# Moving a width-3 convolution wholly onto VectorE in a fused attention, short-convolution and feed-forward layer

**Profiler page.** The page is one execution under the profiler, slowest core; times in us unless marked ns, Lnnn a source line. Parts: engine busy times, 40 slices in busy tenths (PEclk is TensorE's granted clock), DMA queues, the critical chain, the costliest instruction groups (busy, mean ns, idle before and its releaser), DMA issues.

```text
span 3195.6 us, 53682 instructions; the slowest of 8 cores (3174.8 to 3195.6 us)
## 1 busy us (share of the span) xinstructions
PE 3086.9 (97%) x18688; PEld 1504.9 (47%) x18688; DVE 1541.7 (48%) x2301; ACT 966.1 (30%) x1277; POOL 1150.7 (36%) x791
## 2 busy tenths in 40 slices
PE   7999999999898879999999999999999999999998
PEld 3445555555455534444444444444444444444443
DVE  2236667676677844344444443343434443434333
ACT  1126677777676611111111111111111111111110
POOL 1302232233255634343442443434424334244230
PEclk9999999999999989999999999999999999999999
DMA  9798787777787763543544435435344354343531
GB/s 191 132 217 193 168 188 175 193 198 191 175 209 186 187 180 99 182 140 109 173 124 145 146 96 182 144 113 165 116 161 138 104 173 145 114 164 108 175 110 68
DMA packets 364181, 493.28 MB, mean 154 GB/s; under 512 B 174224, under 2 KB 288912, under 8 KB 361488
## 3 DMA queue, kind: packets, MB, share of 16 engines
q1 hardware_dynamic: 228224, 355.81, 35.8%
q0 software_dynamic: 53088, 81.33, 13.6%
q10 hardware_dynamic: 82608, 52.71, 6.8%
HBM read 433.19 MB, written 99.61 MB: 167 GB/s over the span
## 4 chain that ended last, share of the span: by engine, by line
PE 89%; DMA 4%; ACT 2%; DVE 2%; issue 2%; SPq 1%; POOL 0%; ACTq 0%; DVEq 0%; POOLq 0%; another core or an unknown queue 0%
PE ps L887 38%; PE ps L899 19%; PE ps L931 13%; PE ps L860 7%; PE ps L989 5%; PE ps L927 3%; PE ps L959 3%; DMA a_Vt<-vs 2%; DMA a_win<-w_in 1%; ACT a_PT L1100 1%; ACT a_acc L1108 1%; DVE a_acc L1353 0%; SPq L1577 0%; PE ps L847 0%; DMA a_st<-w_o 0%
## 5 line engine op out<-in xcount | busy, mean ns | idle before, releaser
L931 PE MATMUL ps<-a_xT,a_win 128*128 128x512 bf16 x2624 | 609.0, 382 | 29.0 <-ACT a_xT L1037 15.5
L887 PE MATMUL ps<-c_x1T,a_win 128*128 128x512 bf16 (+1 forms) x2816 | 620.4, 377 | 0.0
L887 PE MATMUL ps<-c_x1T,c_wr 128*128 128x512 bf16 (+1 forms) x2784 | 613.8, 377 | 0.0
L1031 ACT ACTIVATE c_sg<-ps 128x512 f32<-128x512 f32 x352 | 210.0, 597 | 1251.8 <-PE ps L887 1251.4
L1225 DVE TENSOR_TENSOR c_hTlo<-ps,c_sg 128x512 bf16<-128x512 f32 x320 | 221.1, 691 | 738.1 <-PE ps L887 726.1
L1100 ACT ACTIVATE a_PT<-ps 128x1024 bf16<-128x1024 f32 x384 | 387.3, 1023 | 134.2 <-PE ps L959 118.9
L887 PEld LDWEIGHTS ps<-c_x1T,a_win 128*128 128x128 bf16 x2816 | 273.6, 98 | 326.8
L887 PEld LDWEIGHTS ps<-c_x1T,c_wr 128*128 128x128 bf16 x2784 | 270.6, 98 | 323.0
L931 PEld LDWEIGHTS ps<-a_xT,a_win 128*128 128x128 bf16 x2624 | 251.8, 98 | 314.0 <-issue 45.8
L1343 DVE TENSOR_TENSOR a_PT<-a_PT,a_et 128x1024 bf16<-128x1024 bf16 x384 | 315.4, 835 | 163.8 <-ACT a_PT L1100 160.9
L1427 POOL TENSOR_TENSOR c_sc<-c_sc,mhalf 128x1 f32<-128x1 f32 x128 | 78.9, 616 | 831.5 <-DVE c_sc L1142 830.9
(11 more groups left out here) (123 smaller groups left out, 2870.4 us busy)
## 6 DMA issues: line engine op xcount, KB each, us to landing
a_win<-wgu SPq DMA_DIRECT2D x176, 512.0 KB, 3.6
c_wr<-wgu SPq DMA_DIRECT2D x174, 512.0 KB, 3.7
a_Vt<-vs SPq DMA_DIRECT2D x256, 192.0 KB, 4.1
yo<-c_ob POOLq DMA_DIRECT2D x63, 512.0 KB, 3.8
a_xT<-xt POOLq DMA_DIRECT2D x23, 1026.0 KB, 14.7
a_Kp<-ks ACTq DMA_DIRECT2D x16, 1024.0 KB, 10.1
a_Vt<-vs SPq DMA_DIRECT2D x64, 240.0 KB, 7.1
vs<-a_vst SPq DMA_DIRECT2D x72, 192.0 KB, 8.9
```

What stands on the lines that cost most here:

```text
L887: mm = e.matmul(pp[u][:, g, cols], lhsT=wr[wr_slot(gi)][:, g, k, :], rhs=x1T[:, k, cols], start=k == 0, stop=k == 7, skip_group_check=True)
L931: mm = e.matmul(bank(b)[:, 0:4 if i < 0 else 512], lhsT=win[:, cb, k, j * 128:(j + 1) * 128], rhs=rhs, start=k == 0, stop=k == 7, skip_gro ...
L1031: e.activation(out=sg[f % 2][:], in_=pp[u][:, 0, :], func=AF.Silu).then_inc(s_sg, 1)
```

**Timings so far.**

| what | value |
|---|---|
| time, median of 3 runs | 3201.75 us (3194.91 to 3273.34) |
| profiled execution: its time, its span | 3197.16 us, 3195.6 us |
| spans of the 8 cores | 3174.8 to 3195.6 us |
| TensorE busy | 3086.9 us, 97% |
| VectorE busy | 1541.7 us, 48% |
| ScalarE busy | 966.1 us, 30% |
| GpSimd busy | 1150.7 us, 36% |
| ScalarE copies of gate_b (L1057) | 64, median 597 ns |
| GpSimd first tap (L1474), 64 | 77.9 us, mean 1217 ns |
| GpSimd product with gate_b (L1490), 64 | 98.0 us, mean 1532 ns |

**Task.**

```python
p = x @ w_in                       # columns: q | k | v | u | gate_b | gate_c, 512 each
attn = _mixed_dilated_attention(q, k, v)
# short convolution, depthwise, width 3, centred:
h = gate_c * u
c = conv_w[0] * h[t-1] + conv_w[1] * h[t] + conv_w[2] * h[t+1]
conv = gate_b * c
mix = concat([_rmsnorm(attn, g_attn), _rmsnorm(conv, g_conv)]) @ w_o
x = _layernorm(ALPHA * x + mix, ln1_g, ln1_b)
ffn = (silu(x @ w_gate) * (x @ w_up)) @ w_down
x = _layernorm(ALPHA * x + ffn, ln2_g, ln2_b)
```

**Modification.** GpSimd's part of the convolution (two taps, their sum, the product with gate_b) is taken out, and so is ScalarE's copy of gate_b. VectorE makes the first tap with a tensor_scalar into `ct`, adds the two others with one scalar_tensor_tensor each, and the eviction of gate_b is now VectorE's product of the PSUM bank with `ct`, written as bf16 straight into `yst`. The three operations on `ct` stand in program order right behind the eviction of u; before, GpSimd's stood one product later and the third tap two more. There are three `ct` buffers in place of two, six `yst` buffers in place of three, and the store of `yst` comes two products after the eviction and not six. The buffers `gbp` and `t0` are gone. The attention and everything after the projections are as before, but for one wait on the stores of `yst` that comes a tile earlier.

```diff
...
 CFG = (1, 4, 16)
 HQ = 2048
-NXT, NST, NPT, NV, NYST = 3, 6, 5, 4, 3
+NXT, NST, NPT, NV, NYST = 3, 6, 5, 4, 6
 NB = NOWN // 512
 NX1, NX2 = 7, 3
...
 NSEQ = len(XSEQ)
 SHARED = {(0, 8): (1, 0), (0, 9): (1, 1), (1, 2): (0, 10), (1, 3): (0, 11)}
-YLATE = 6
+YLATE = 2
 UNITS = [(c, h, hp) for c in range(2) for h in range(2) for hp in range(4)]
 NG = len(UNITS) * 24
...
                     self.defer(1, "vm", p)
             elif kind == "u":
-                self.defer(1, "conv", i, j)
+                self.tl.append(("conv", i, j))
             elif kind == "gb":
-                self.defer(3, "ym", p)
                 self.defer(YLATE, "sty", p)
         elif item[0] == "vm":
             self.defer(1, "stvm", item[1])
-        elif item[0] == "conv":
-            self.defer(2, "cvd", *item[1:])
 
     def product(self, kind, c, n, j, i):
...
                     nst += 1
             else:
-                self.ev_eng[p] = "D" if kind in ("u", "uE") else "A"
+                self.ev_eng[p] = "A" if kind in ("gc", "gcE") else "D"
         self.evA = tally(p for p in evacs if self.ev_eng[p] == "A")
         self.evD = tally(p for p in evacs if self.ev_eng[p] == "D")
...
     hedge = a("hedge", [128, 4, 4], F32)
     hkeep = a("hkeep", [128, 4, 2], F32)
-    ct = ar("ct", 2, [512], F32)
-    gbp = ar("gbp", 2, [512], F32)
-    t0 = a("t0", [128, 512], F32)
+    ct = ar("ct", 3, [512], F32)
     yst = ar("yst", NYST, [512], BF16)
     et = a("et", [128, 3 * 4, 512], BF16)
...
                             w.wait_ge(s_evD, P1.evD[P1.u_list[g - 2]])
                         e.activation(out=gcs[g % 2][:, 0:nt], in_=bank(b)[:, 0:nt], func=AF.Copy).then_inc(s_evA, 1)
-                    elif kind == "gb":
-                        k = P1.gb_use[p]
-                        if k >= 2:
-                            w.wait_ge(s_ym, k - 1)
-                        e.activation(out=byr(gbp[k % 2]), in_=res(bank(b)), func=AF.Copy).then_inc(s_evA, 1)
                     elif kind == "v":
                         if P1.v_use[p]:
...
                     w.wait_ge(s_prod, len(prods))
                     w.wait_ge(s_evA, len(P1.evA))
-                    w.wait_ge(s_ym, n_ym)
                 elif t[0] == "sq" and t[1] == 0:
                     w.wait_ge(s_y2, 16)
...
                     if tb == 1:
                         w.wait_ge(s_ats, 16 * len(UNITS))
+                    if tb * 4 + tt >= 3:
                         for i in range(NYST):
                             w.wait_ge(s_yst[i], 16 * len([1 for s, u in P1.y_slot.values() if s == i]))
...
                     hs, ph = k % 2, 1 - k % 2
                     if k >= 2:
-                        w.wait_ge(s_cd, P1.cv[P1.ctiles[k - 2], 3])
+                        w.wait_ge(s_cv, 3 * P1.cv[P1.ctiles[k - 2], 3])
                     if k == 0:
                         w.wait_ge(s_x0a, 16)
...
                         else:
                             e.tensor_tensor(out=hedge[:, j, :], in0=bank(b)[:, 0:4], in1=gcs[g % 2][:, 0:4], op=ALU.mult).then_inc(s_evD, 1)
+                    elif kind == "gb":
+                        s, use = P1.y_slot[p]
+                        k = P1.gb_use[p]
+                        if use:
+                            w.wait_ge(s_yst[s], 16 * use)
+                        w.wait_ge(s_cv, 3 * (k + 1))
+                        e.tensor_tensor(out=byr(yst[s]), in0=res(bank(b)), in1=res(ct[k % 3]), op=ALU.mult).then_inc(s_evD, 1)
                     elif kind == "v":
                         if P1.v_use[p]:
...
                         else:
                             e.tensor_copy(out=st[s], in_=bank(b)).then_inc(s_evD, 1)
-                elif t[0] == "cvd":
+                elif t[0] == "conv":
                     i, j = t[1:]
-                    n = P1.cv[i, j]
-                    c = ct[(n - 1) % 2]
+                    h, n = hb[P1.ctile[i] % 2], P1.cv[i, j] - 1
+                    c, k = ct[n % 3], 3 * n
+                    cw = lambda q: cwt[:, 3 * j + q:3 * j + q + 1]
                     w.wait_ge(s_const["cw"], 16)
-                    w.wait_ge(s_cv, 3 * n)
-                    e.scalar_tensor_tensor(out=c, in0=hb[P1.ctile[i] % 2][:, j, 2:514], scalar=cwt[:, 3 * j + 2:3 * j + 3], in1=c, op0=ALU.mult, op1=ALU.add).then_inc(s_cd, 1)
+                    w.wait_ge(s_hbg, P1.ctile[i] + 1)
+                    w.wait_ge(s_evD, P1.evD[P1.u_of[j, i]])
+                    if n >= 3:
+                        w.wait_ge(s_evD, P1.evD[gb_list[n - 3]])
+                    e.tensor_scalar(out=c, in0=h[:, j, 1:513], scalar1=cw(1), scalar2=None, op0=ALU.mult).then_inc(s_cv, 1)
+                    w.wait_ge(s_cv, k + 1)
+                    e.scalar_tensor_tensor(out=c, in0=h[:, j, 0:512], scalar=cw(0), in1=c, op0=ALU.mult, op1=ALU.add).then_inc(s_cv, 1)
+                    w.wait_ge(s_cv, k + 2)
+                    e.scalar_tensor_tensor(out=c, in0=h[:, j, 2:514], scalar=cw(2), in1=c, op0=ALU.mult, op1=ALU.add).then_inc(s_cv, 1)
                 elif t[0] == "vm":
                     p = t[1]
...
                 elif t[0] == "wguc":
                     e.dma_start(out=wgu[t[1]].rearrange("p (g n) -> p g n", g=4), in_=w_gu_d[t[1]].rearrange("g p n -> p g n")).then_inc(s_wguc[t[1] % 4], 16)
-                elif t[0] == "conv":
-                    i, j = t[1:]
-                    h, n = hb[P1.ctile[i] % 2], P1.cv[i, j] - 1
-                    c, k = ct[n % 2], 3 * n
-                    cw = lambda q: cwt[:, 3 * j + q:3 * j + q + 1]
-                    w.wait_ge(s_const["cw"], 16)
-                    w.wait_ge(s_hbg, P1.ctile[i] + 1)
-                    w.wait_ge(s_evD, P1.evD[P1.u_of[j, i]])
-                    if n >= 2:
-                        w.wait_ge(s_ym, n - 1)
-                    e.tensor_scalar(out=c, in0=h[:, j, 1:513], scalar1=cw(1), scalar2=0.0, op0=ALU.mult, op1=ALU.add).then_inc(s_cv, 1)
-                    if k:
-                        w.wait_ge(s_cv, k)
-                    e.tensor_scalar(out=t0[:], in0=h[:, j, 0:512], scalar1=cw(0), scalar2=0.0, op0=ALU.mult, op1=ALU.add).then_inc(s_cv, 1)
-                    w.wait_ge(s_cv, k + 2)
-                    e.tensor_tensor(out=c, in0=c, in1=t0[:], op=ALU.add).then_inc(s_cv, 1)
-                elif t[0] == "ym":
-                    p = t[1]
-                    kind, c, n, j, i, b = prods[p]
-                    s, use = P1.y_slot[p]
-                    k = P1.gb_use[p]
-                    g, cv = gbp[k % 2], ct[k % 2]
-                    if use:
-                        w.wait_ge(s_yst[s], 16 * use)
-                    w.wait_ge(*ev_sem(p))
-                    w.wait_ge(s_cd, k + 1)
-                    e.tensor_tensor(out=byr(yst[s]), in0=byr(g), in1=res(cv), op=ALU.mult).then_inc(s_ym, 1)
             for t in P2.tl:
                 tokens(t)
 
```

More of the change, by code:

```diff
@@ L713, in build_nc @@
     g_list = list(P1.g_use)
+    gb_list = list(P1.gb_use)
     edge_u = [p for p in P1.u_list if prods[p][0] == "uE"][-1]
@@ L719, in build_nc @@
     st_no = tally(P2.st_list)
-    n_ym = len(P1.gb_use)
     s_const = {k: sem("in_" + k) for k in ("vld", "cw", "gc", "et", "lnp1", "lnp2")}
@@ L755, in build_nc @@
     s_cv = sem("conv_op_done")
-    s_ym = sem("y_op_done")
     s_keep = sem("h_kept")
-    s_cd = sem("conv_third_added")
     s_wos = sem("wo_scaled")
@@ L1092, in _ @@
                     g0 = c * 4096 + (n - 2) * 512
-                    w.wait_ge(s_ym, P1.gb_use[p] + 1)
+                    w.wait_ge(s_evD, P1.evD[p])
                     e.dma_start(out=ys[j, :, g0:g0 + 512], in_=yst[s]).then_inc(s_yst[s], 16)
```

**Estimate beforehand.** TensorE was taken to bound the kernel; about half of 18 us of its waits (11.6 and 6.3 us) would be won, 9 us off 3,202, giving 3,193 us, between 3,174 and 3,218.

**After the run.** The edit cost 0.68% of the run time.

The kernel became slower: 3220.42 us (median of 4 runs, 3219.16 to 3262.9) against 3200.79 us of the kernel before, timed beside it. The ratio is 1.0068, with a 95% interval of 1.0053 to 1.0083, or some 20 us. In some executions the cores of a die showed a lower granted clock and took longer (one of the four of each kernel here, 3262.9 and 3273.34 us); the ratios leave these out, the medians of this paragraph do not.

What follows compares the result with a forecast made beforehand.

Steps and rivals of the forecast that it cites:

- the price of the work on VectorE: Projection stage: three more VectorE operations, about 1.9 us for each of 64 units, 42 us more in the dense stretch.
- what the table product gives back: Dense stretch: 83 VectorE table products, averaging 1.015 us, 0.69 where GpSimd is quiet, may give back 27 us.
- The sum of 182: Dense stretch, 880 to 1,095 us: VectorE would go from 167 to about 182 us busy of 215.
- gate_b's product out of PSUM: Projection stage, on VectorE: the gate_b product was priced like the u product, at 0.681 us.
- VectorE at 85%, so TensorE is still the limit: Dense stretch: VectorE at about 182 of 215 us, 85%, would leave TensorE as the limit.
- the list of waits that the change could touch: TensorE's waits behind the exponentials, 11.6 us, and behind the u product, 6.3 us; about half would be won, 9 us.
- the place: The change acts only in the projection stage, before about 1,100 us, most densely between 880 and 1,095 us.
- the case for a slower kernel: Taps' run delays table products and gate_b's eviction: 1.2 us a unit gives 3,270 us, 0.3 about 3,210; over 2% slower: 0.03.

**Why the prediction was wrong.**

**The outcome and its cause.** The prediction was 3,193 us, a gain of 9 us; the kernel lost some 20 us (ratio 1.0068, 1.0053 to 1.0083). The main cause is the time that the added taps take on VectorE while TensorE runs the attention between the projections. With two of the three taps left out (1.5 us of VectorE a unit, 96 us in all) and the rest of the change kept, the time was that of the kernel before: ratio 0.9996 (0.9982 to 1.0011). Within that stage, on the six cores whose matmul records are complete, TensorE's idle time went from 47.5 to 58.8 us and its busy time from 814.6 to 817.9 us. The largest part of the idle time is one wait: TensorE's second attention product waits for VectorE to add the last block out of the only PSUM accumulator, 7.5 us in 3 waits before, 20.1 us in 19 waits after on the slowest cores, since the addition often stands behind u's eviction and three taps. Part of the added busy time is the clock's: behind one such wait of 2.08 us TensorE's granted clock was at its lower level (0.50, 1.2 GHz) for 3.4 us, and 12 projection matmuls took 4.45 us in place of 2.77; over the stage it was there for 24.4 us before and 29.4 us after, on the mean of the eight cores.

**Right: the price of the work on VectorE.** About 1.9 us a unit was forecast, less what the table product gives back, and a VectorE that is busy for 182 us of the dense 215 us. It was 180.5 of 214. The multiply-adds took 0.75 us, the first tap, put at 0.4 to 0.7 us, took 0.49, and the table product fell to 0.69 us with GpSimd silent. That the sum of 182 was met is partly luck: gate_b's product took 0.33 us more than priced, some 8 us there, but the attention's normalisation, which the sum left out, gave 5 us back (from 861 to 683 ns, 28 of them) and the table product 3 us more than the 27 that were forecast. The Trainium skill, "SBUF — State Buffer", section "SBUF: two separate sides", says that VectorE and GpSimd share one port pair under an exclusive lock, also where a VectorE operation has two inputs in SBUF and GpSimd reads SBUF. The trace agrees: over the whole stage the table product, whose inputs both lie in SBUF, took 835 ns on average before, 688 ns after, and 762 ns where GpSimd got gate_b's product back.

**Mis-sized: gate_b's product out of PSUM**, priced like u's product at 0.68 us, took 1.02 us. It did not matter for the time: with gate_b back on ScalarE and GpSimd the ratio was 1.0058 (1.0038 to 1.0078), the same loss. Most of what this would have freed on VectorE went back into slower operations, of the table product above all: 64 operations of 1.0 us fewer, but only 13.5 us less of busy time.

**Failed: "VectorE at 85%, so TensorE is still the limit".** This step took the share of a busy engine for the test of whether its work is on the path. VectorE is busy for 75% of the stage after the change and for 70% before, and idles a quarter of it; nevertheless its operations delay TensorE, in pieces of about 1 us. It works in program order, and TensorE has little to go on with meanwhile: one accumulator, and two banks for the projections. The Trainium skill, "PSUM — Partial Sum Buffer", section "Engine vs sequencer instructions", says that VectorE's queue is strictly first in, first out. The timeline agrees: a block ready at 725.7 us was added at 729.70 us, behind four operations of the convolution, and TensorE idled for 2.08 us.

**Failed: the list of waits that the change could touch.** It had the waits on the exponentials (11.6 us) and on u's product (6.3 us), of which half was to be won. They came to 10.0 and 5.1 us on the slowest core, 2.8 us less and not 9. The wait on the accumulation, 7.5 us in the same view, was left out, and it was the one that grew. Of its 7.5 us, 6.3 were a single wait near the end of the stage, at 1,100 us, so most additions waited for nothing; their distance from a wait was not to be seen in that sum.

**Failed: the place.** The forecast was worked out where the convolution is densest, from 880 us. That stretch did not get longer (215 and 214 us). Of the loss, 7.8 us arose before 442 us and 10.8 us between 700 and 804 us, in tiles in which key, value and query products run beside the convolution.

**Half right: the case for a slower kernel.** The forecast named the taps' run in program order ahead of table products and gate_b's eviction, and 3,210 us at a cost of 0.3 us for each of 56 units. The run was the right suspect; what waited behind it was the addition out of the accumulator. In time it was about 0.35 us a unit. The forecast's two sums here start from different times: 3,270 us (at 1.2 us a unit) is counted from 3,202, the kernel before, and 3,210 from the forecast gain, 3,193. Counted from 3,202, 0.3 us a unit gives 3,219 us, which is what was measured and 1 us outside the range, whose top was 3,218 us.

**Order or amount.** That only the place ahead of the addition costs was tested and is wrong. With the taps issued one at a time, the wait on the accumulation fell from 20.1 to 8.6 us, but that on gate_b's bank rose from 2.9 to 17.5 us, and the ratio was 1.0047 (1.0009 to 1.0085). All waits of TensorE on VectorE together were 35.0 us, against 32.3 with the taps in one run and 19.8 before the change (means over the cores). With one tap, and the other two's work put behind each addition, the ratio was 1.0114 (1.0098 to 1.0131): against the kernel with one tap, the same 96 us of VectorE cost about 23 us in the run and about 38 us there. Some 10 us of the latter are not waits: TensorE's busy time in the stage was 823.8 us, against 813.5 with one tap. Most of this can be the clock's, as the granted clock was at the lower level for 41.4 us, against 25.7. So every place that was tried costs, and the places differ.

**What stays open.** How much the best order would save, and whether VectorE's work is all that costs: the kernel with spread taps and gate_b back on ScalarE and GpSimd took 3208.9 and 3211.8 us in one comparison, and 1.0086 (1.0071 to 1.0101) of the kernel before in another, with nearly equal waits on VectorE (22.1 and 23.2 us) and longer ones on the loads of V (10.5 and 13.9 us). What lengthens those loads was not tried. On the mean of the cores other waits than those on the accumulation and on gate_b's bank moved too, by 1 to 3 us each, up and down.

**What to carry to other kernels.**

An engine that works in order and clears buffers of which there are one or two can cost the bounding engine time at 70 to 75% busy. Before work is moved onto it, list every wait of the bounding engine on it, the short ones too, and see for each what would stand ahead of its releaser in program order; a free 25% is no slack if the operation that is wanted comes behind 2.7 us of others. To know whether order or amount is to blame, leave part of the work out, and then put the same work back in another place: here the first took the whole loss away, and the second brought back more than it. And a wait of the bounding engine can cost more than its own length, where the granted clock falls behind it.

**What the runs showed of the hardware.**

- The product of a PSUM bank with an f32 tile, written as bf16 through rearranged views on all three operands, took 1.02 us; the u product of the same size, with plain views and an f32 output, took 0.68 us. The bf16 output alone does not cost it: the feed-forward part's product of a PSUM bank with an f32 tile, plain views and bf16 output, took 0.69 us (320 of them). Nor does a rearranged PSUM input and output: a plain copy of 128x512 out of PSUM to bf16 with the same views took 0.69 us (33 of them). What is left is the rearranged second input, or all of it together; that was not tried.
- GpSimd's silence is worth 147 ns to each table product on the average of the stage (835 to 688 ns), and 56 us in all (315.4 to 259.2 us). This gift is lost again in part as soon as one GpSimd operation a unit returns (762 ns).
- Behind a wait of TensorE of 2.08 us its granted clock was 0.50 for 3.4 us; behind another of 2.17 us, 30 us later on the same core, it did not fall.
